# Dilated attention pairs: scores of two tiles in a row, and the first head's turn ahead of the value products

## The edit

The scores of tiles 2 and 3, of 4 and 5, and of 6 and 7 are made one right behind the other, in tiles 1, 3 and 5 of a dilated pair; in tiles 2, 4 and 6 none are made. In tiles 2, 4 and 6 TensorE's `turn(n, 0)` stands in front of the first head's value products of the tiles before, ScalarE's `hi(n, 0)` in front of its `y_copy`, and VectorE's `lo(n, 0)` in front of its `y_add`.

```diff
+    def turn_first(P, n):
+        return kind_of(P) == "A" and n in (2, 4, 6)
+
@@ ScalarE
+                if turn_first(P, n):
+                    hi(P, n, 0, kind)
                 if last:
                     y_copy(*last, 0, kind_of(last[0]))
-                hi(P, n, 0, kind)
+                if not turn_first(P, n):
+                    hi(P, n, 0, kind)
@@ VectorE
                 for m in range(2):
                     if after:
                         ttr(*after, m)
+                if turn_first(P, n):
+                    lo(P, n, 0, kind)
                 if last:
                     y_add(*last, 0)
-                if n < NQ - 1:
+                if n < NQ - 1 and not turn_first(P, n):
                     lo(P, n, 0, kind)
@@ TensorE
-                if after and not late_scores and not values_first:
+                if after and not late_scores and not values_first and not (kind == "A" and n in (2, 4, 6)):
                     qk(*after)
+                if kind == "A" and n in (1, 3, 5):
+                    qk(P, n + 2)
...
+                    if turn_first(P, n):
+                        turn(P, n, 0, kind)
                     e.wait_ge(S["vlo_done"], issued(P, n))
                     pv(*last, 0)
                 if values_first:
                     qk(*after)
-                turn(P, n, 0, kind)
+                if not turn_first(P, n):
+                    turn(P, n, 0, kind)
```

## The computation

```python
DILATED_PAIRS = ((128, 1), (512, 4), (2048, 16))

def dilated_window_branch(q, k, v, slopes, window, dilation):
    ...
    s = jnp.einsum('bhrnqd,bhrnkd->bhrnqk', qb, kb) * (HEAD_DIM ** -0.5)
    s = s - (slopes[:, None, None] * dist[None])[None, :, None, None]
    s = jnp.where(valid[None, None, None], s, -jnp.inf)
    m = jnp.max(s, axis=-1, keepdims=True)
    p = jnp.exp(s - m)
    l = jnp.sum(p, axis=-1, keepdims=True)
    o = jnp.einsum('bhrnqk,bhrnkd->bhrnqd', p, vb) / l
    ...

def dilated_mixture_attention(q, k, v):
    ...
    wts = jax.nn.softmax(jnp.stack(lses, axis=0), axis=0)
    y = wts[0][..., None] * outs[0]
    for i in range(1, len(outs)):
        y = y + wts[i][..., None] * outs[i]
    return y
```

## Baseline

| what | before |
|---|---|
| median of three runs | 2511.36 us (2511.26 to 2511.93) |
| the profiled execution's own time | 2509.87 us |
| its span | 2507.7 us |
| TensorE busy | 2483.4 us, 99% |
| VectorE busy | 1771.6 us, 71% |
| ScalarE busy | 1152.3 us, 46% |
| GpSimd busy | 444.2 us, 18% |
| TensorE's share of the chain that ended last | 94% |

### Profiler output for the unedited kernel

How to read it: one execution, slowest core, us unless ns; L and a number is a source line. 1 busy time by engine, 2 the same in 40 slices (tenths; PEclk the granted TensorE clock), 3 DMA queues, 4 the chain that set the end, 5 groups by cost and what they waited for, 6 DMA issues and landing times.

```text
span 2507.7 us, 34964 instructions
## 1 busy us (share of the span) xinstructions
PE 2483.4 (99%) x12891; PEld 2046.2 (82%) x12891; DVE 1771.6 (71%) x2655; ACT 1152.3 (46%) x2012; POOL 444.2 (18%) x345
## 2 busy tenths in 40 slices
PE   9999999999999999999999999999999999999998
PEld 7888877788888888888888888888888888888887
DVE  6665655756888888666577777777657888887655
ACT  6565645534333333445445555556343333334433
POOL 1322032401333233000000000000002333232000
PEclk9999999999999999999999999999999999999999
DMA  3222254632544435866111111112334444447764
GB/s 131 62 63 75 61 127 118 217 106 89 195 142 178 157 143 189 314 218 216 53 50 50 48 50 50 50 49 73 116 109 147 176 148 164 161 154 257 249 194 151
DMA packets 189171, 332.38 MB, mean 133 GB/s; under 512 B 59728, under 2 KB 67792, under 8 KB 180816
## 3 DMA queue, kind: packets, MB, share of 16 engines
q1 hardware_dynamic: 154208, 320.62, 37.7%
q10 hardware_dynamic: 34800, 9.60, 1.7%
HBM read 238.24 MB, written 91.91 MB: 132 GB/s over the span
## 4 chain that ended last, share of the span: by engine, by line
PE 94%; DVE 3%; ACT 1%; DMA 1%; issue 1%; POOL 0%; SPq 0%; ACTq 0%; DVEq 0%; POOLq 0%
PE PS L2491 21%; PE PS L2403 18%; PE PS L2404 18%; PE PS L2405 18%; PE PS L2662 4%; PE PS L2594 4%; PE PS L2618 3%; PE PS L2610 1%; PE PS L2639 1%; PE PS L2411 1%; PE PS L2505 1%; PE PS L2579 1%; PE PS L2643 1%; PE PS L2565 1%; PE PS L2548 0%
## 5 line engine op out<-in xcount | busy, mean ns | idle before, releaser
L2491 PE MATMUL PS<-HH,WS 128*128 128x512 f32 x1536 | 517.5, 402 | 3.2 <-DVE HL L1709 2.0
L2491 PEld LDWEIGHTS PS<-HH,WS 128*128 128x128 f32 x1536 | 285.4, 188 | 61.3 <-DVE HL L1709 2.8
L2491 PE MATMUL PS<-HL,WS 128*128 128x512 f32 x768 | 301.8, 393 | 0.0
L2192 DVE TENSOR_TENSOR SPLIT<-RAWI,SPLIT 128x1024 fp32r<-128x1024 f32 x154 | 194.2, 1264 | 148.0 <-ACT SPLIT L1537 147.6
L1537 ACT ACTIVATE SPLIT<-RAWI 128x1024 fp32r<-128x1024 f32 x154 | 163.1, 1060 | 207.1 <-PE PS L2405 149.4
L2403 PE MATMUL PS<-TH,WS 128*128 128x512 f32 x640 | 249.2, 389 | 2.1 <-ACT SIL L1529 2.1
L2404 PE MATMUL PS<-TL,WS 128*128 128x512 f32 x640 | 249.0, 389 | 0.0
L2405 PE MATMUL PS<-TH,WS 128*128 128x512 f32 x640 | 249.0, 389 | 0.0
L2403 PE MATMUL PS<-SPLIT 128*128 128x512 f32 x616 | 240.0, 390 | 0.0
L2405 PE MATMUL PS<-SPLIT 128*128 128x512 f32 x616 | 239.7, 389 | 0.0
L2404 PE MATMUL PS<-SPLIT 128*128 128x512 f32 x616 | 239.6, 389 | 0.0
(11 more groups left out here) (289 smaller groups left out, 4982.5 us busy)
## 6 DMA issues: line engine op xcount, KB each, us to landing
WR<-wstrips SPq DMA_DIRECT2D x224, 256.0 KB, 2.7
RAWI<-ab_scratch SPq DMA_DIRECT2D x154, 256.0 KB, 4.2
ab_scratch<-SIL SPq DMA_DIRECT2D x132, 256.0 KB, 2.0
WD<-wdown SPq DMA_DIRECT2D x22, 1024.0 KB, 7.3
wd_scratch<-WD SPq DMA_DIRECT2D x22, 1024.0 KB, 4.0
RAWI<-wd_scratch SPq DMA_DIRECT2D x88, 256.0 KB, 3.3
UR<-wstrips SPq DMA_DIRECT2D x80, 256.0 KB, 3.1
RAWI<-wdown SPq DMA_DIRECT2D x66, 256.0 KB, 3.7
```

The lines of the kernel that those rows point to most:

```text
L2192: e.tensor_tensor(SPLIT[m % 6][:, 1], RAWI[:, m % 4], f(SPLIT[m % 6][:, 0]), ALU.subtract).then_inc(S["ilo"], 1)
L2491: last = e.matmul(ps, wt, xt, start=g == 0, stop=g == 23)
```

## On the chip

Run time stayed within half a per cent, up by 0.37%.

The kernel with the change takes 2520.35 us (median of 7 runs, 2517.55 to 2522.11), the kernel before, timed beside it, 2511.26 us (2510.12 to 2512.38): a ratio of 1.0037, with a 95% interval from 1.0028 to 1.0046. It is 9.1 us slower. The profiled execution took 2520.5 us and its span is 2518.4 us.

What follows compares the result with a forecast made beforehand. TensorE's own sequence was taken to bound the dilated pairs, almost without a gap. 2511.4 - 2.5 (entries saved) + 10 (waits for the addition) = about 2518 us, rounded down; range 2510 to 2526 us.

Steps and rivals of the forecast that it cites:

- The wait for the addition in nine tiles: Second head's value products, even tiles of pairs 0 to 2: longer wait for the PSUM bank VectorE's addition empties, about +9 us.
- The size of the single wait: Per even tile, before the second head's value products: 0.3 to about 1.6 us in the tile shown; without trailing split, 0.5 to 1.
- Pair 3: Last dilated pair: the same wait for the addition adds only about +1 us, as more projection products cover it.
- The twelve entries into the 64-row score products: Tiles 3, 5, 7 of four pairs: twelve entries, each roughly 0.2 us above ordinary pace, go; about -2.5 us.
- The scores' new wait, for the exponentials of the tile in hand, should be met already: Paired score blocks on TensorE: their new wait for the current tile's exponentials should add nothing; no size given.
- The way to the other side: Bias-and-minimum passes run so early that the addition is never late; only saved entries count: 2509 us, no separate chance given.
- passes that might start earlier: VectorE's bias-and-minimum passes may now start earlier; the reason for rounding the sum down to about 2518 us.

## Afterwards

### Why the prediction was right

The forecast was 2518 us, between 2510 and 2526; the measured time is 2520.35, or +9.1 us where +7 was forecast. The kernel is slower because TensorE waits in each even tile from 2 on for VectorE's addition (`y_add`), which frees the PSUM bank for the second head's value products (`pv`). These waits grew by 9.2 us in pairs 0 to 2 and by 1.7 in pair 3, and the stretch of the dilated pairs, the stage, is 9.3 us longer; all other gains and losses cancel to within 2 us.

- **The wait for the addition in nine tiles was put at about +9 us; it is +9.2.** Its cause was named rightly: the low half (`lo`) of the turned head in front of the addition, the high half (`hi`) in front of ScalarE's copy (`y_copy`), and scores (`qk`) that no longer keep TensorE busy meanwhile. The change took 2520.35 us beside 2511.26 of the kernel before. With the low half alone put back behind the addition the kernel took 2514.70 us, with the high half behind the copy as well 2512.52, each beside 2510.33 of the kernel before; the stage fell by 4.95 and by another 2.15 us. With everything in the changed order, but four more projection products of 0.23 us ahead of the wait in the nine tiles, it took 2513.71, beside 2510.31. TensorE's `turn` in front costs nothing by itself: with both halves behind and the turn in front the stage is 232.18 us, with the turn behind too 232.24.
- **The size of the single wait came out right in part by luck.** Where a weight split trails into the tile the forecast had the wait grow from 0.3 to 1.6 us, and where none does it put 0.5 to 1 us. A split trails into all nine tiles, and all nine wait 1.0 to 1.1 us for the addition. The 0.3 us of before was misread, too: it is idle time ahead of a weight load for which the profile names no releaser. The seven products in front took 1.75 us where 1.70 is their time without a wait, so TensorE itself lost 0.05 us there.
- **In tile 4 a second wait was left out.** The first head's products wait 0.75 us for the low half of the values (`vlo`); before, 0.9 us of scores stood in front of them and covered all but 0.1 of it. With the 1.0 us in front of the second head's that makes 1.8 us in two places, where the forecast put 1.6 in one: it counted the missing cover for the second head only. With the scores of two tiles in a row and nothing else changed, where the turn doesn't cover it either, the profile counts 0.95 us of idle time there, and 0.52 with the whole change.
- **Pair 3 was put at +1 us; its wait for the addition is +1.7.** Besides, TensorE now waits in its tiles 2 and 6 for the low half of the tile before, 1.1 us each. The forecast didn't have this term, and the missing scores make it, not the turn's new place: with the scores alone moved the wait there is 1.2 and 1.0 us, with the turn alone moved 0.1 and 0.8, and before the change it was 0.2 and 0.75.
- **The twelve entries into the 64-row score products were put at -2.5 us.** Two score blocks one behind the other take 1.61 us where one takes 0.90, and the gap of about 0.1 us ahead of a block is also saved: 0.28 us each, -3.4 in all. The moved scores cover 3.2 us of older waits besides, which the forecast didn't have. That the sum came out near is in part luck: all that adds came to 15.9 us where 10 were forecast, all that saves to 6.6 where 2.5 were. The forecast's own terms add up to 2518.9 us; it was rounded down for passes that might start earlier, and they did not.
- **"The scores' new wait, for the exponentials of the tile in hand, should be met already" held.** In pair 1 the second block starts 0.8 us behind the first, with no idle time.
- **The way to the other side was that the bias-and-minimum passes (`ttr`), their scores made a tile ahead, would run early and let the addition be on time.** It did not come: their data was there, but on VectorE they stood behind a weight split and, in tiles 2 and 6, the evacuation of a projection. In tile 2 of pair 1 they began at 135.72 us, right as those ended. The trace of before had it: in tile 4 the passes began at 147.71 us, as the weight split of 146.51 us ended, and not when their scores came. Having the data early helps nothing when the engine reaches the work late. With the paired scores alone and the addition put ahead of these passes, the kernel took 2510.14 us beside 2510.31 of before, no difference that can be measured.

The two parts of the change neither help nor harm each other much. The paired scores alone cost 1.8 us, the turn and its two halves in front alone 6.8 us, together 8.6 of the 9.1. The 1.8 us are not clear of the noise of the times; the stage, 2.25 us longer, shows them.

The Trainium skill says, on the page "Perfetto Trace Analysis", in the section "Tensor Engine Instruction (MATMUL, LD_WEIGHTS)", that VectorE and ScalarE take their instructions strictly in order. The trace agrees: with the change an addition whose input, the copy, began at 153.62 us and took 0.59, began at 154.63, behind a low half that began at 154.03.

What stays open: how the wait for the low half in pair 3 and the wait for the values would go away. No kernel was run for either. Nor was the high half put in front of the copy alone, or put back alone.

### What to carry to other kernels

Find what holds the busiest engine's next step, and follow that operation back in the program of the engine that does it: what stands in front of it there counts as much as its own inputs. Here one 0.69 us operation put in front of a bank's release, nine times and three, cost 4.95 us of the stage. And a piece of work that is moved away leaves the waits behind it uncovered, in its old place: list all the waits that it covered, not only the one that is meant, and those that it will cover in the new place.

### What the runs showed of the hardware

The cost of going over from 128-row to 64-row products and back could be read directly, since only the order changed. A block of twelve score products took 0.90 us up to the next block, two blocks in a row 1.61. The lines of TensorE's timeline after, pair 1, tile 1:

```profile
125.11 0.61 PE L2556 MATMUL PS<-KS,QS 64*128 64x256 f32 x6
125.79 0.28 PE L2573 MATMUL PS<-KCH,QC 64*128 64x256 f32 x2
125.91 0.52 PE L2556 MATMUL PS<-KS,QS 64*128 64x256 f32 x6
126.51 0.28 PE L2573 MATMUL PS<-KCH,QC 64*128 64x256 f32 x2
126.72 0.66 PE L2618 MATMUL PS<-IDENT,E 128*128 128x128 f32 x4
```

Between two pairs of 64-row products the step is 0.12 us (125.79 to 125.91), the second block starting like any other pair; from the last pair to the 128-row turn it is 0.21 us (126.51 to 126.72), about 0.1 more. Within a block that follows 128-row products the first pair takes about 0.1 us longer than within one that follows another block (0.61 for 0.52 in the L2556 lines), and the gap ahead of it is about 0.1 us. Together these are the 0.28 us that each of the second blocks saved: the price of one round trip. The Trainium skill's page "TensorEngine Tiling (Array Packing)", section "Key Properties", says that changing the tiling mode drains TensorE. The longer steps fit that; that a drain makes them no run here shows.
